# One layer of a hybrid decoder: q and k of three groups transposed by DMA, and the stages of the mixer replanned

### Which function is being tuned?

```python
h = rmsnorm(x, norm1_g)
proj = h @ w_in                                   # (tokens, 1024) @ (1024, 3584)
q, k, v, g, bg, cg, xt = jnp.split(proj, splits, axis=-1)
qh = rotary(q, pos); kh = rotary(k, pos) * RET_HD ** -0.5
o, R_new = retention_chunkwise(qh, kh, v, ret_state)   # chunks of 128, 4 heads of 128
o_ret = silu(g) * (groupnorm(o) * ret_gn_g)
u = cg * xt
o_conv = bg * sum(conv_w[j] * ext[:, j:j + L] for j in range(3))   # ext: conv_state, then u
x = x + concat([o_ret, o_conv]) @ w_out
h2 = rmsnorm(x, norm2_g)
x = x + (silu(h2 @ w_gate) * (h2 @ w_up)) @ w_down
y = rmsnorm(x, norm_f_g)
# the new conv rows and the new retention states are outputs too
```

### What was edited?

It edits six things. `BY_PE` makes TensorE also transpose x of tiles 4 and 5. For groups 1 to 3 step 0 of R is no longer work of TensorE and ScalarE: SyncE's queue issues a transposing DMA from `qk_tok` into `qkT`, after the tile's q and k are there and the output matmuls of the tile before are done. `SPARE` puts four matmuls, whose result nothing reads, ahead of the first projection step. The load of g1 goes ahead of the first x tile, the loads of the second and third x tile go ahead of the table `cs`, and the third no longer waits for the first normalised tile. The first three words of `FIRST` are now three loads of w_in. `FIRST`, `MIDDLE` and `LAST` are written anew throughout.

```diff
--- before.py
+++ after.py
@@ -29,12 +29,14 @@
 HB = DEC_PER // 2
 HALF_POS = SEQ // 2
 SOON = 4
+SPARE = 4
 LATER = 10
 NFA = 8
 NFB = NFC - NFA
 MIX = [[0, 1, 2, 3], [4, 5, 6, 7], [8, 9, 10, 11], [12, 13, 14, 15], [SMP]]
 FFN = [[0, 1, 2, 3], [4, 5, 6, 7], [8, 9, 10], [11, 12, 13], [14, 15, SMP]]
 PASSES = FFN + FFN
+BY_PE = tuple(range(6)) + (SMP,)
 CLOSING = FFN[-1][-1]
 IN_FFN = "FDEUITA"
 
@@ -47,16 +49,16 @@
 
 
 
-FIRST = ("K0 Y0 K0 X0 Y0 X0 K0 Y0 K0 P0 X0 P0 X0 P0 Y0 Q0 K0 P0 K0 X4 Q0 Y4 Q0*2 K0 P4 Q0 K0 Q0 Q4 Q0 Q4 Q0 R0.00 K0 Q0 "
-         "R0.01 Q0 P1 R0.02 Q4 Q0*2 R0.03 R0.10 G4 Y1 X1 C0 Z4 G0 R0.11 P1 C0 G0 X1 G0*2 R0.12 R0.20 C0 R0.04 R0.13 C0*2 "
-         "R0.14 P1 Y1 R0.21 C0 R0.22 R0.30 X1 C0 Y1 C0 R0.31 C0*3 R0.23 R0.32 R0.24 X1 C0 P1 R0.33 Y1 ")
-MIDDLE = ("Qn Xm Qn {0} Qn {1} Pm {0} {2} Qn J4 Gn Rn.00 Gn Ym Rn.01 {2} Ym Gn {2} Xm Qn Bo Rn.02 Qn No Bo Rn.03 Bo Gn S4 "
-         "Mo Rn.10 Pm No Bo Qn Rn.11 Xm Qn J4 Mo Rn.04 Bo Qn Rn.12 Ho Bo J4 Ho Pm S4 Rn.20 Rn.13 No Ym Mo Cn Bo*2 No Qn Ho "
-         "Rn.14 Rn.21 Xm S4 Qn*2 Rn.22 Mo Cn*2 Rn.30 Ho Cn J4 Rn.23 Rn.31 Cn Ym Cn Rn.24 Rn.32 Cn*4 Rn.33 Cn S4 Rn.34 Cn "
+FIRST = ("K0*3 Y0 K0 X0 Y0 P0 X0*2 Y0 X0 K0 Y0 P0 Q0 P0 X4 Y4 Q0 P0 Q0*3 K0 P4 Q0 Q4 Q0 K0*2 Q0*2 R0.00 Q0 R0.01 Q4 R0.02 "
+         "Q0 R0.10 Z4 Q4 G0 X1 Q0 R0.03 K0 C0 R0.11 G0 X1 Y1 R0.12 Y1 R0.20 C0 G0 P1 R0.21 G0 R0.13 X1 R0.04 C0 P1 G4 "
+         "R0.22 C0*3 X1 R0.30 Y1 R0.31 R0.14 C0 R0.23 C0*3 R0.32 C0 R0.24 P1 R0.33 Y1 C0 P1 ")
+MIDDLE = ("Xm Pm Qn*2 {0} Pm J4 Qn*2 {2} Rn.00 {1} {0} Ym {2} Xm Gn Qn Gn*2 Rn.01 Ym Bo Qn Rn.02 Bo No*2 Bo*2 Mo Rn.10 J4 "
+         "{2} S4 Rn.11 Qn Rn.03 Mo Gn Rn.12 S4 Xm Rn.20 Pm Qn Bo Ho Bo Rn.13 No Ym Rn.04 Cn Bo Qn Xm J4 Rn.14 Ho Qn Rn.21 "
+         "Mo Cn Qn No Cn Bo Rn.22 S4 Rn.30 Cn Rn.23 Mo Cn Qn Ho Rn.24 Rn.31 Cn Ym Cn J4 Ho Rn.32 Cn*3 Rn.33 S4 Cn Rn.34 Cn "
          "Pm ")
-LAST = ("G3 Q3*2 G3 Q3 R3.00 Q3 A1 S4*2 L0 G3 Q3 A0 G3 R3.01 B2 S4 R3.02 Q3 B2 N2 R3.03 M2 B2*2 R3.10 N2 Q3 M2 R3.11 Q3 "
-         "V4 Q3 R3.12 B2*2 H2 R3.04 H2 B2 N2 M2 R3.13 Q3 H2 R3.20 B2 Q3 R3.14 B4 N2 C3 L0 R3.21 Q3 C3*2 A2 M2 R3.22 L0 C3 "
-         "R3.30 C3 B4 R3.23 L0 R3.31 C3 R3.24 C3 R3.32 N4 C3 H2 C3 R3.33 C3 R3.34 C3 M4 H4 C3 ")
+LAST = ("Q3 A0 Q3 G3 Q3 S4 G3*2 Q3 B2 G3 L0 Q3 R3.00 S4 Q3 S4 R3.01 Q3 N2 R3.02 B2 A1 V4 M2 B2 R3.10 B2 Q3 R3.03 R3.11 M2 "
+         "H2 N2 Q3 B2 H2 C3 R3.12 B2 R3.20 R3.04 B2*2 N2 M2 C3 Q3 H2 R3.21 B4 R3.13 N2 A2 Q3 C3 M2 R3.22 C3*2 R3.30 R3.23 "
+         "Q3 C3 R3.14 R3.31 C3 H2 L0 B4 N4 R3.32 M4 R3.33 C3 L0 C3 R3.24 C3*3 R3.34 L0 H4 ")
 DRAIN = ("F0 W0 F0*2 B3 V3 B3 F0 B3 F0 B3 F0 M3 N3 M3 F0 N3 F0 W0 H3 N3 B3 F0 A3 H3 B3 M3 F0 H3 F0*2 N3 B3*2 F0*3 H3 M3 F0 ")
 FIRST_PASS = ("F1*4 A4 F1*2 I0*4 F1*2 L0 F1*8 L0 D0*8 T0*4 F2*2 L0 F2*4 I1*4 F2*6 L0 F2*4 D1*8 L0 T1*4 F3*6 I2*3 F3*4 L0 F3*6 "
               "D2*6 L0 T2*3 F4*6 I3*3 W1 F4*10 D3*6 T3*3 F5*6 I4*3 W1 F5*10 D4*6 T4*3 ")
@@ -129,7 +131,7 @@
         T = PASSES[g] if st in IN_FFN else MIX[g]
         if st == "X":
             xo[T[k]] = len(xo)
-        elif st == "P" and g in (0, 4):
+        elif st == "P" and T[k] in BY_PE:
             tp["x", T[k]] = len(tp)
         elif st == "Z":
             b("z")
@@ -146,7 +148,7 @@
             b(("v", g))
         elif st == "R":
             t, r = T[k // 5], k % 5
-            if r == 0:
+            if r == 0 and t < 4:
                 tp["qk", t] = len(tp)
             elif r == 1:
                 so[t] = len(so)
@@ -384,6 +386,7 @@
         pt_free, s_free, o_free = sem("pt_free"), sem("s_free"), sem("o_free")
 
         sq_done = [sem("sqx_done"), sem("sqh_done"), sem("sqy_done")]
+        qkT_in = sem("qkT_in")
         rbf_done, warm = sem("rbf_done"), sem("warm")
 
         identb_done, hb0_done, hb3_done, y_done = sem("identb_done"), sem("hb0_done"), sem("hb3_done"), sem("y_done")
@@ -448,7 +451,7 @@
             if ("x", t) in TP:
                 turned_out(e, ("x", t))
             else:
-                e.wait_ge(h1_in, 16 * (XO[t] - 4))
+                e.wait_ge(h1_in, 16 * (t + 2 - len(BY_PE)))
 
         def last_conv(g):
             return ("c", 4, None, 2) if g == 4 else ("c", g, 3, 2)
@@ -493,7 +496,7 @@
             for stage, g, k in WORK:
                 T = PASSES[g] if stage in IN_FFN else MIX[g]
                 N = 128 * len(T)
-                if stage == "P" and g in (0, 4):
+                if stage == "P" and T[k] in BY_PE:
                     pe.wait_ge(hb0_done, XO[T[k]] + 1)
                     turn(("x", T[k]), 8, lambda a: hb0[:, a * 128:(a + 1) * 128])
                 elif stage == "Z":
@@ -506,6 +509,10 @@
                 elif stage == "Q":
                     blk, s = qstep(g, k)
                     t = T[s]
+                    if t == 0 and blk == BQ:
+                        turned_out(pe, ("x", 0))
+                        for _ in range(SPARE):
+                            pe.matmul(pS[:, :, :], lhsT=identb[:, :], rhs=h1T[0][:, 0:4, cols(0)], start=True, stop=True)
                     pe.wait_ge(w_in_in[blk], 16)
                     h1_in_place(pe, t)
                     dense(("q", t, blk), [(h1(g)[:, kc, cols(t)], w_in[blk][:, kc, :]) for kc in range(8)], 512)
@@ -536,11 +543,14 @@
                 elif stage == "R":
                     s, r = divmod(k, 5)
                     t = T[s]
-                    if r == 0:
+                    if r == 0 and t < 4:
                         pe.wait_ge(qk_done, max(RO[t, BQ], RO[t, BK]) + 1)
                         turn(("qk", t), 8, lambda a: qk_tok[:, slot(t), a // 4, (a % 4) * 128:(a % 4 + 1) * 128])
                     elif r == 1:
-                        turned_out(pe, ("qk", t))
+                        if t < 4:
+                            turned_out(pe, ("qk", t))
+                        else:
+                            pe.wait_ge(qkT_in, 16 * (t - 3))
                         if SO[t]:
                             pe.wait_ge(s_free, SO[t])
                         for h in range(4):
@@ -671,7 +681,7 @@
                         for half, bk in enumerate((pS, pO)):
                             act.wait_ge(g1_full, half + 1)
                             act.activation(out=g1b[:, half * 512:(half + 1) * 512], in_=bk[:, :, :], func=AF.Copy).then_inc(g1_done, 1)
-                elif stage == "P" and g in (0, 4):
+                elif stage == "P" and T[k] in BY_PE:
                     t = T[k]
                     turned(act, ("x", t))
                     act.activation(out=h1(g)[:, :, cols(t)], in_=pT[:, :, :], func=AF.Copy).then_inc(pt_free, 1)
@@ -820,7 +830,7 @@
                     t = T[k]
                     i = XO[t]
                     dve.wait_ge(rs_done[0], i + 1)
-                    if 0 < i < 6:
+                    if i and BY_X[i - 1] in BY_PE:
                         turned(dve, ("x", BY_X[i - 1]))
                     elif i:
                         h1_in_place(dve, BY_X[i - 1])
@@ -1140,10 +1150,9 @@
                     if 2 <= g < 4:
                         filled(sp, last_conv(g - 2))
                     sp.wait_ge(hb0_done, i + 1)
-                    if 0 < g < 4:
+                    if T[k] not in BY_PE:
                         sp.dma_start_transpose(out=h1(g)[:, :, cols(T[k])], in_=hb0[:, :]).then_inc(h1_in, 16)
                     if i == 0:
-                        load_x(2)
                         load_x(3)
                     elif i == 1:
                         load_x(4)
@@ -1170,6 +1179,15 @@
                         sp.dma_start(out=g2b[:, :], in_=g2b_d).then_inc(g2_in, 16)
                         load_state(1)
                         load_state(0)
+                elif stage == "R" and g and k % 5 == 0:
+                    t = T[k // 5]
+                    sp.wait_ge(qk_done, max(RO[t, BQ], RO[t, BK]) + 1)
+                    if t == 4:
+                        sp.wait_ge(s_full, SO[SMP] + 1)
+                    else:
+                        sp.wait_ge(o_full, OO[t - 1] + 1)
+                    sp.dma_start_transpose(out=qkT[:, :, :], in_=qk_tok[:, slot(t), :, :].rearrange("p a n -> p (a n)")
+                                           ).then_inc(qkT_in, 16)
                 elif stage == "A":
                     if g == 0:
                         filled(sp, last_conv(2))
@@ -1243,11 +1261,12 @@
                     sp.wait_ge(rf_out[it % 2], 16 * (it // 2 + 1))
                     load_state(it + 2)
 
+            sp.dma_start(out=g1b[0:1, :], in_=g1_d).then_inc(g1_in, 16)
             load_x(0)
             sp.dma_start(out=identf[:, :], in_=ident_d).then_inc(id_in, 16)
-            sp.dma_start(out=g1b[0:1, :], in_=g1_d).then_inc(g1_in, 16)
+            load_x(1)
+            load_x(2)
             load_cs(0)
-            load_x(1)
             for n in range(len(WORK) + LATER):
                 if n < len(WORK):
                     at_once(*WORK[n])
```

### What did one profiled run look like?

How to read it: one execution, slowest core, us unless ns; L and a number is a source line. 1 busy time by engine, 2 the same in 40 slices (tenths; PEclk the granted TensorE clock), 3 DMA queues, 4 the chain that set the end, 5 groups by cost and what they waited for, 6 DMA issues and landing times.

```text
span 848.3 us, 13745 instructions; the slowest of 8 cores (846.6 to 848.3 us)
## 1 busy us (share of the span) xinstructions
PE 810.7 (96%) x4512; PEld 419.8 (49%) x4512; DVE 368.2 (43%) x700; ACT 214.3 (25%) x438; POOL 174.1 (21%) x288
## 2 busy tenths in 40 slices
PE   2797999999999999999999999999999999999996
PEld 1354466555555544444455554444444465564552
DVE  1535776894786568442323223122422332322323
ACT  3253434524432433121010110101211121211211
POOL 2651245515542544010010100000100100100001
PEclk9999899999999999999999999999999999999998
DMA  9999746744756869988899797760320140320301
GB/s 189 172 185 187 193 89 194 217 112 103 234 150 94 144 177 172 205 188 199 126 219 216 120 224 161 120 182 18 110 90 1 50 124 2 93 57 25 125 2 74
DMA packets 107497, 113.31 MB, mean 134 GB/s; under 512 B 34531, under 2 KB 89315, under 8 KB 107430
## 3 DMA queue, kind: packets, MB, share of 16 engines
q1 hardware_dynamic: 64598, 72.33, 31.8%
q0 software_dynamic: 37936, 26.74, 24.8%
q10 hardware_dynamic: 4896, 13.37, 4.1%
HBM read 95.84 MB, written 35.72 MB: 155 GB/s over the span
## 4 chain that ended last, share of the span: by engine, by line
PE 90%; DVE 3%; issue 2%; POOL 1%; DMA 1%; ACT 1%; DVEq 0%; POOLq 0%; ACTq 0%; SPq 0%
PE pb L467 64%; PE pb L632 19%; PE pb L586 2%; PE pT L484 1%; DMA xr<-x 1%; PE pb L475 1%; DVE hb L827 1%; ACT on L658 1%; PE pO L557 0%; DVE Ccp L810 0%; DMA g1b_sb<-g 0%; POOL grstd L1033 0%; PE pO L560 0%; PE pI L563 0%; DVE u L885 0%
## 5 line engine op out<-in xcount | busy, mean ns | idle before, releaser
L467 PE MATMUL pb<-h2T,gu 128*128 128x384 bf16 (+1 forms) x1760 | 326.2, 347 | 0.0
L467 PEld LDWEIGHTS pb<-h2T,gu 128*128 128x128 bf16 x1760 | 172.2, 98 | 152.0
L968 DVE TENSOR_TENSOR aT<-pb,sgg 128x384 bf16<-128x384 f32 (+1 forms) x110 | 67.2, 611 | 229.3 <-PE pb L467 225.9
L753 ACT ACTIVATE sgg<-pb 128x384 bf16<-128x384 f32 (+1 forms) x110 | 58.6, 532 | 314.9 <-PE pb L467 305.3
L467 PE MATMUL pb<-h1T,w_in 128*128 128x512 bf16 x512 | 118.7, 383 | 0.0
L632 PE MATMUL pb<-wdnB,aT 128*128 128x512 bf16 x476 | 103.6, 379 | 0.0
L975 DVE TENSOR_TENSOR xr<-pb,xr 128x512 f32<-128x512 f32 x68 | 47.0, 692 | 107.5 <-PE pb L632 107.5
L1019 POOL TENSOR_SCALAR ms<-ss 128x1 f32<-128x1 f32 x50 | 11.3, 226 | 392.1 <-ACT junk L645 391.2
L467 PE MATMUL pb<-w_in,h1T 128*128 128x512 bf16 x384 | 90.4, 383 | 0.0
L467 PEld LDWEIGHTS pb<-h1T,w_in 128*128 128x128 bf16 x512 | 49.0, 99 | 54.2 <-issue 2.2
L632 PEld LDWEIGHTS pb<-wdnB,aT 128*128 128x128 bf16 x476 | 46.6, 98 | 55.8
(11 more groups left out here) (113 smaller groups left out, 606.7 us busy)
## 6 DMA issues: line engine op xcount, KB each, us to landing
xr<-x_s SPq DMA_DIRECT2D x34, 512.0 KB, 7.4
xr<-x SPq DMA_DIRECT2D x19, 512.0 KB, 6.5
x_s<-xr ACTq DMA_DIRECT2D x17, 512.0 KB, 3.9
x_s<-xr SPq DMA_DIRECT2D x17, 512.0 KB, 4.7
y<-xr SPq DMA_DIRECT2D x16, 512.0 KB, 2.6
xin<-x SPq DMA_DIRECT2D x14, 512.0 KB, 6.2
w_in<-w_in POOLq DMA_DIRECT2D x7, 1024.0 KB, 27.3
gu<-w_gate POOLq DMA_DIRECT2D x11, 512.0 KB, 10.1
```

Source lines behind the costliest of these rows:

```text
L467: ins = pe.matmul(bk[:, 0:N], lhsT=lhsT, rhs=rhs, start=(i == 0), stop=(i == len(chunks) - 1))
L753: act.activation(out=sgg[n % 2][:, 0:N], in_=bk[:, 0:N], func=AF.Silu).then_inc(free_sem(("f", g, fc, 0)), 1)
L968: dve.tensor_tensor(out=aT[:, a_slot(g, fc), 0:N], in0=bk[:, 0:N], in1=sgg[FO[g, fc] % 2][:, 0:N], op=ALU.mult).then_inc(free_sem(("f", g, ...
```

### What were the times without the change?

| | before |
|---|---|
| time, median of 3 runs | 850.93 us (849.89 to 851.2) |
| profiled execution, its own time | 850.26 us |
| span of its slowest core | 848.3 us |
| TensorE (PE) busy | 810.7 us (96%) |
| VectorE (DVE) busy | 368.2 us (43%) |
| ScalarE (ACT) busy | 214.3 us (25%) |
| GpSimd (POOL) busy | 174.1 us (21%) |
| share of TensorE in the chain that ended last | 90% |
| PE busy in 0 to 20, 20 to 30, 30 to 50 us | 5.77, 6.00, 17.73 us |
| PE busy in 50 to 75, 75 to 100, 100 to 125 us | 25.00, 19.11, 24.37 us |
| DMA share in 0 to 20, 20 to 30, 30 to 50, 50 to 75, 75 to 100 us | 0.91, 1.11, 1.12, 1.16, 0.82 |

### What was expected?

TensorE was taken to bound the kernel, busy 810.7 of 848.3 us. Terms 4.5 (transposes) + 2 (start) + 2 (VectorE gaps) - 1 (DMA stalls) gave 7.5 us less, 843.4 us; forecast 843.5 us, between 836 and 852.

### What happened to the run time?

Change in run time: -0.44%.

The changed kernel takes 847.03 us (median of 17 runs, 843.95 to 850.06) against 850.42 us of the kernel before in the same sets; the ratio is 0.9956, with a 95% interval of 0.9946 to 0.9966. The profiled execution took 850.06 us, and the span of its slowest core, core 2, is 848.1 us. Executions in which cores of one die showed a lower clock are left out of the experiments' figures; the old kernel with two loads later had no others, so only cores 2 to 7 of one execution are quoted for it, and no time.

What follows compares the result with a forecast made beforehand.

Steps and rivals of the forecast that it cites:

- the sum: Mixer's TensorE stream, network untouched: 4.5 + 2 + 2 - 1 = 7.5 us less.
- Twelve sets of transposes less, two more, 1 us of waiting for the DMA: Mixer's TensorE: 5.4 us of q and k transposes go, 0.9 us return; scores stall 1 us on transposing DMAs.
- the condition: Scores' wait for transposing DMAs mostly hidden: words put four or five projection steps, about 7 to 9 us, between.
- The start: First projection step some 4 us sooner; full DMA engines delay later w_in blocks, so 2 us counted.
- VectorE's idle gaps: TensorE idle 4.46 and 1.43 us behind a slow VectorE queue; new order may remove part, 2 us counted.
- The way to a slower kernel: Transposing DMAs queue behind 512 KB loads, most tiles' scores wait 1 to 2 us, clock drops: about 856 us; slower 0.20.
- one TensorE stream: The gain was taken as what the mixer's TensorE stream loses or gains, TensorE being busy 810.7 of 848.3 us.

### Why the time came out inside the range and above the forecast

The forecast was 843.5 us, a gain of 7.5 us from the kernel's 850.93; measured are 847.03 us, 3.4 us less than before. The direction was right. That the time fell inside the range of 836 to 852 us, and within 4 us of the forecast, is in part luck: two errors of opposite sign partly cancelled. The mixer gained more than the sum had, and a larger loss behind the mixer was missing from it.

The main cause of the small gain is a collision of transfers where the mixer hands over to the network, and its last output projections alternate with the first network matmuls. The first network matmul comes 10.3 us sooner (mean of the cores), and 1.9 to 8.8 us of that are given back before the first w_down matmul. There the store and the load of a residual tile took 8.80 and 9.88 us on the slowest core, while the first w_down block was still in flight; TensorE waited 6.09 us for the PSUM bank behind them. The DMA share was 1.06 on that core from 347 to 366 us, against 0.62 in the same words before the change (slowest core, 356 to 367 us). With the two w_down loads asked for later and nothing else touched, the wait was gone on all eight cores and the kernel took 842.26 us, 1.06% less than before (0.84 to 1.29). The same move in the old kernel gave a ratio of 1.0002 (0.9986 to 1.0018), so it wins nothing of its own: the change is worth some 9 us, and some 5 of them were lost in the hand-over.

- **Twelve sets of transposes less, two more, 1 us of waiting for the DMA.** Forecast 4.5 - 1 = 3.5 us. From the first projection step to the first network matmul TensorE was busy 3.6 us less (303.4 to 299.8, mean of the cores). One x transpose moved from ahead of that step to behind it, so 9 sets of 0.45 us, 4.05 us, were to be expected there: the size was about right. For the transposing DMAs TensorE waited 0.1 us on the mean instead of 1. But the condition was understated: it holds only with words set for it. With the transposing DMA alone in the old words, the scores waited up to 14.67 us for one transpose and the kernel took 875.8 us; with TensorE turning q and k in the new words, the kernel took 1.48% longer than before (1.22 to 1.74). Neither half pays alone.
- **The start.** Counted as 2 us of some 4, on the ground that full DMA engines would take the rest back later. The first projection step came 2.6 us sooner (24.3 to 21.7 us on the mean), and in the waits behind it nothing was taken back: TensorE waited 0.04 us for later w_in blocks. What held the step below 4 us is the block for q itself. The sum had it landed by about 19.75, which is right for the slowest core before; in the new order it landed at 20.5 to 22.9 us (15.4 to 21.2 before), and TensorE waited 3.4 us for it. Which of the loads moved ahead delays it was not tested. The four spare matmuls, missing from the sum, ran ahead of this wait (1.91 us on the slowest core) and so cost nothing.
- **VectorE's idle gaps.** Counted as 2 us of 5.9. The waits on the masked scores went from 6.8 us to none (mean of the cores), and one of 2.1 us for an x tile went too, but the new order brought some 5 us of shorter waits on VectorE and ScalarE. All idle time of this part of the mixer fell by 4.1 us. Together 2.6 + 3.6 + 4.1 make the 10.3 us, where the sum had 7.5.
- **The way to a slower kernel.** It was told as transposing DMAs that queue behind 512 KB loads, with gaps that lower the clock. In the changed kernel TensorE hardly waits for them: 0.3 us on the slowest core. The picture fits another place: it was the 512 KB residual tiles that met the weights, and the granted clock did fall behind the gap, to 0.70 over 10 us.
- **The step that failed** is the sum itself, which ended where the mixer ends. It took a microsecond won in the mixer for one won at the end, since the network is untouched. But the network's weights come by transfers that the faster mixer doesn't hasten: the DMA share from 325 to 350 us was 1.20 before and is 1.14 on the slowest core now, and with two of the gate and up loads asked for some 9 us earlier the last of them landed no earlier, and the kernel took 0.17% less than before (0.01 to 0.34), no better than the change as it stands. A mixer that ends early is not the only way there: with two gate and up loads asked for later in the old kernel, the same stretch grew by 2.6 to 7.8 us.
- **The slowest core.** The forecast spoke of one TensorE stream. The give-back differs from core to core, so that the spans, 846.6 to 848.3 us before, are now 837.9 to 848.1. In the profiled executions their mean fell from 847.6 to 842.4 us and that of the slowest core from 848.3 to 848.1, and the time is that of the core that fared worst.

The Trainium skill, page "DMA: Bandwidth & Descriptors", section "Issuing engines are not separate DMA queues", says that transfers started by ScalarE, SyncE and GpSimd all run on the same 16 DMA engines and interleave. The traces agree with that: ScalarE's store and SyncE's load took 8.80 and 9.88 us beside GpSimd's weight loads, and 4.2 and 4.5 us on a core where the w_down load had been moved away.

What stays open: why one core loses 1.9 us and another 8.8 in the same execution. How long the w_down block is still in flight explains only part of it, and no run here separates the DMA engines from what the cores share of the memory.

### What carries over to other kernels?

When a stage gets shorter, look at the transfers of the next one: list what is in flight when it now begins, and whether a small transfer that frees a buffer must pass through. Where the DMA engines are full, asking earlier for the large loads may do nothing, as here; ask later for what is needed last (here the w_down blocks, first used over 40 us behind the wait), which won back the lost time by moving two words. And a transposing DMA in place of TensorE was here a change of plan, not of an instruction: take it only together with an order that leaves each transpose its time and keeps its queue free.

### What did the runs show of the hardware?

The granted clock fell behind the gap. Behind the wait of 6.09 us, sixteen matmuls took 6.18 us where sixteen take 3.62 us elsewhere in the same kernel, so the wait cost 2.6 us more than its length. The windows of core 2 (us, busy times, then granted clock, DMA share, GB/s):

```profile
366.00:376.00 10.00, 9.21 (x31) 3.73 (x33) 4.46 (x6) 2.23 (x4) 0.79 (x2) 0.70 0.93 207
```

The mean of 0.70 lies between the two levels, 1.2 and 2.4 GHz. On core 0, with gaps of 1.08 and 0.49 us in the same words, the clock stayed at 1.00 from 350 to 370 us.

Issuing a transposing DMA cost SyncE more than a plain one: 1.24 us (median of q and k's in the changed kernel) against 0.34 for the load of a residual tile. In busy DMA engines the issue itself took longer: with the transposing DMA alone in the old words, four in a row held the queue for 17.31 us, at a DMA share of 1.30 in 290 to 300 us.
